# Expert layer of a two-block model: from split-precision items to plain fp32 on four column groups

## What was changed

Every item is done in plain fp32, with its tokens in groups of 32 columns, and items are sized by load.

- Places by rank hold 96 (expert 0), 160, 96, 96, 96, 64, 32 and 32 tokens; up to five spare items of 96. The order is 96, 32, 160 with 32, 96, 96, 64, 96, where the last runs in a loop that takes the spare ones too; the rest is written out without loops.
- An item's tokens are parts of 64 or 32. A part of 64 takes two of the four column groups for each half of the block's columns: four groups in turn, twice as many matmuls as before for the same columns. A part of 32 has the even and odd rows of the contraction in different groups, and DVE adds the two sums (`both_rows`).
- The items of 160 and 32 are one group: block by block of up columns, first the large, then the small; then the large one's down products, then the small one's.
- The splits of weights, tokens and inner values are gone, with `w_hi`, `w_lo`, `h_hi`, `h_lo`, `x_hi`, `x_lo`, `he_hi`, `he_lo`. The space gives five more places for halves: 12 instead of 7. SP waits until PE has used the half 12 before.
- Token copies go over ACT alone. `gather` is plain fp32. `scatter` takes the two row halves of each part apart, as they hold different columns.
- In the last up block, of 512 columns, a matmul streams 256 columns, and there are twice as many for each half.

```diff
-LIGHT_CAP = 64
-N_HEAVY, N_LIGHT = 5, 3
-SPARE = 4
+SPARE = 5
+PLACE_CAPS = (96, 160, 96, 96, 96, 64, 32, 32)
+SPARE_CAP = 96
+SLOT_PLACE = (0, 6, 1, 7, 2, 3, 5, 4)
+HALVES, UP_HALVES = 42, 28
+PLACES = 12
+LARGE, MIDDLE, LOW, SMALL = (64, 64, 32), (64, 32), (64,), (32,)
...
+GROUPS = (one(0, MIDDLE, (0, 1), (2, 3), (4, 5), (6, 7)),
+          one(1, SMALL, (0,), (2,), (4,), (7,)),
+          Group(2, (LARGE, SMALL), (0, 1, 6, 6), (2, 3, 7, 7), (4, 5, 4, 5), (0, 1, 6, 7), (2, 3, 4, 5), (0, 1, 2, 3), (3, 3, 6, 2), 4),
+          Group(4, (MIDDLE,), (2, 3), (0, 1), (4, 5), (6, 7), (0, 1, 4, 5), (2, 3), (2, 2), 2),
+          one(5, MIDDLE, (0, 1), (2, 3), (4, 5), (6, 7)),
+          one(6, LOW, (0,), (2,), (4,), (6,), put_parts=2))
+LAST = one(7, MIDDLE, (0, 1), (2, 3), (4, 5), (6, 7))
...
+                        for q in own:
+                            _, pw, _, slot0 = parts[q]
+                            to = (grp.up3 if mat else grp.up1)[q]
+                            for i, k in enumerate(ks):
+                                for b in range(2):
+                                    moving = w[:, i, width * b:width * b + width]
+                                    if pw == 64:
+                                        for tg in range(2):
+                                            r = 64 * b + 32 * tg
+                                            mm = pe.matmul(psum[r:r + 32, to, 0:width], x_full[:, k, slot0 + 32 * tg:slot0 + 32 * tg + 32],
+                                                           moving, start=(k == 0), stop=(k == KT - 1))
+                                    else:
+                                        r = 32 * b + 64 * (k % 2)
+                                        mm = pe.matmul(psum[r:r + 32, to, 0:width], x_full[:, k, slot0:slot0 + 32],
+                                                       moving, start=(k < 2), stop=(k >= KT - 2))
...
+            def scatter(flushed, n_parts, banks):
+                pe.wait_ge(s_ye_sb, 2 * flushed)
+                pe.wait_ge(s_put_sb, flushed)
+                for j in range(4):
+                    for p in range(n_parts):
+                        for half in range(2):
+                            rows = slice(64 * half, 64 * half + 64)
+                            mm = pe.matmul(psum[:, banks[2 * half + j // 2], T * (j % 2):T * (j % 2) + T],
+                                           ye[p][rows, j * P:(j + 1) * P], putT[rows, p, :],
+                                           start=(p == 0), stop=(p == n_parts - 1))
...
-                    if light is None:
-                        dve.wait_ge(s_split_hi, QUARTERS * it + q + 1)
-                        dve.tensor_tensor(w_lo[:, q % SPLIT, :], quarter_of(q), w_hi[:, q % SPLIT, :].bitcast(F32), ALU.subtract
-                                          ).then_inc(s_split_lo, 1)
...
+            def both_rows(to, b, width):
+                dve.tensor_copy(cross_sum[0:64, to, 0:width], psum[64:128, b, 0:width])
+                dve.drain()
+                return dve.tensor_tensor(cross_sum[0:64, to, 0:width], psum[0:64, b, 0:width], cross_sum[0:64, to, 0:width], ALU.add)
```

More of the change, by code:

```diff
@@ L69 @@
 UP_BLOCKS = -(-D_EXPERT // UP_WIDE)
[L70 to L93, removed]
+HALVES, UP_HALVES = 42, 28
+PLACES = 12
+def up_half(m):
+    block, r = divmod(m, 8)
+    if block < UP_BLOCKS - 1:
+        return block, r // 4, [2 * (r % 4), 2 * (r % 4) + 1]
+    return block, r // 2, [4 * (r % 2) + k for k in range(4)]
+def block_halves(block):
+    return 8 if block < UP_BLOCKS - 1 else 4
@@ new lines, with before, events_of, crosses_of @@
+LAST = one(7, MIDDLE, (0, 1), (2, 3), (4, 5), (6, 7))
+TAIL = (0, 1, 4, 5, 2, 3, 6, 7)
+FLUSH_AT, ADD_AT, PUT_AT, PUT_SB_AT, SELECT_AT, GATHER_AFTER = 1, 3, 4, 5, 12, 5
+def before(count, n=len(GROUPS)):
+    return sum(count(g) for g in GROUPS[:n])
+def events_of(g):
+    return UP_BLOCKS * len(g.parts())
+def crosses_of(g):
+    return UP_BLOCKS * len(g.small_parts())
+def halves_of(g):
+    return HALVES * len(g.members)
+STATIC_HALVES = before(halves_of)
+LOOP_PLACES = [(STATIC_HALVES + j) % PLACES for j in range(7)]
@@ L96 @@
+STATIC_USES = [len(range(p, STATIC_HALVES, PLACES)) for p in range(PLACES)]
 ADA_BANKS = (4, 5)
@@ L130, in landed, with landed2 @@
     return 16 * sum(parts(m) for m in range(n % RING, n + 1, RING))
+def landed2(n):
+    return 16 * sum(parts(m) for m in range(n % RING, N_FIRST, RING)) + 16 * (n // RING + 1)
 QUARTER, SPLIT = SLOT // 4, 4
-QUARTERS, UP_QUARTERS = 4 * PER_EXPERT, 4 * UPS
 HALF = SLOT // 2
[L139 to L157, removed]
 FU_PAIR = 4
@@ L755, in _, with half @@
[L755 to L762, removed]
+            def half(e, m, p, count):
+                place = half_place(p)
+                if m < UP_HALVES:
+                    block, mat, ks = up_half(m)
+                    w = A["o_exp_w3" if mat else "o_exp_w1"][0, e]
+                    dst = place.rearrange("p (k n) -> p k n", k=len(ks))
+                    src = cols(w, UP_WIDE * block, 2 * sub_block(block), (P * ks[0], P * ks[-1] + P))
+                else:
+                    at = 256 * (m - UP_HALVES)
+                    dst = place
+                    src = A["o_exp_w2"][0, e, at:at + 256, :].rearrange("(p two) n -> p (two n)", two=2)
+                if count is not None:
+                    sp.wait_ge(s_half_used, count)
+                sp.dma_start(dst, src).then_inc(place_in[p], 16)
@@ L1936, in _ @@
                 dve.memset(slot_place[:, t:t + 1], float(place))
-            for t in range(N_ITEMS + 1):
-                heavy = t < N_EXPERTS and SLOT_PLACE[t] < N_HEAVY
-                dve.memset(heavy_off[:, t:t + 1], float(LIGHT_CAP) if heavy else 0.0)
             dve.wait_ge(s_small_in, 64)
```

759 lines of the change are left out of this document (421 added, 338 removed).

## The computation

```python
D_FF, N_EXPERTS, TOP_K, D_EXPERT = 2816, 8, 2, 3584

def _swiglu(h, w1, w3, w2):
    return (jax.nn.silu(h @ w1) * (h @ w3)) @ w2

def _moe(h, router, w1, w3, w2):            # h: 256 tokens x 1024
    logits = (hf @ router).astype(jnp.float32)
    top_v, top_i = lax.top_k(logits, TOP_K)
    top_w = jax.nn.softmax(top_v, axis=-1)
    gates = jnp.sum(jax.nn.one_hot(top_i, N_EXPERTS) * top_w[..., None], axis=-2)
    for e in range(N_EXPERTS):
        y = y + gates[:, e:e + 1] * _swiglu(hf, w1[e], w3[e], w2[e])
```

## The kernel as it stood

| | |
|---|---|
| median of 3 runs (range) | 2447.69 us (2445.62 to 2450.97) |
| profiled execution, span | 2444.9 us |
| TensorE busy | 2300.5 us (94%) |
| VectorE busy | 1315.6 us (54%) |
| ScalarE busy | 968.4 us (40%) |
| read from HBM | 577.57 MB |

### One profiled run, no edit

How to read it: one execution, slowest core, us unless ns; L and a number is a source line. 1 busy time by engine, 2 the same in 40 slices (tenths; PEclk the granted TensorE clock), 3 DMA queues, 4 the chain that set the end, 5 groups by cost and what they waited for, 6 DMA issues and landing times.

```text
span 2444.9 us, 30631 instructions
## 1 busy us (share of the span) xinstructions
PE 2300.5 (94%) x11294; PEld 1681.8 (69%) x11294; DVE 1315.6 (54%) x1999; ACT 968.4 (40%) x1410; POOL 57.2 (2%) x93
## 2 busy tenths in 40 slices
PE   6999899999889799999999999999999999999997
PEld 3557688888445688358735888887333678788997
DVE  4796532345224588129714989896111367634554
ACT  4124322244214376028514878785000233403443
POOL 0000000000040000000000000000000300000000
PEclk8999999999999899999999999999999999999999
DMA  9893323322220399999899999898999422224441
GB/s 385 330 356 102 98 78 102 103 95 74 67 76 34 105 341 341 378 416 371 336 397 413 377 339 364 330 372 326 404 412 411 175 103 104 104 104 163 182 172 52
DMA packets 170926, 580.12 MB, mean 237 GB/s; under 512 B 7744, under 2 KB 32448, under 8 KB 148032
## 3 DMA queue, kind: packets, MB, share of 16 engines
q1 hardware_dynamic: 170672, 578.12, 62.8%
q0 software_dynamic: 144, 0.52, 0.1%
HBM read 577.57 MB, written 1.05 MB: 237 GB/s over the span
## 4 chain that ended last, share of the span: by engine, by line
PE 79%; DVE 8%; DMA 7%; DVEq 3%; issue 2%; ACT 1%; SPq 0%; ACTq 0%
PE psum L818 16%; PE psum L819 16%; PE psum L820 16%; PE psum L811 14%; DMA ring<-in_o_exp_w 6%; PE psum L1192 5%; PE psum L1206 3%; DVE region L2017 2%; PE psum L834 1%; DVEq L2020 1%; PE psum L1159 1%; PE psum L1149 1%; DVE region_r L2346 1%; DVE rstd L1875 1%; PE psum L1146 1%
## 5 line engine op out<-in xcount | busy, mean ns | idle before, releaser
L818 PE MATMUL psum<-region_r 128*128 128x512 f32 (+1 forms) x2072 | 768.6, 371 | 41.2 <-DVE region_r L2346 14.6
L819 PE MATMUL psum<-region_r 128*128 128x512 f32 (+1 forms) x1976 | 720.1, 364 | 0.0
L820 PE MATMUL psum<-region_r 128*128 128x512 f32 (+1 forms) x1976 | 719.8, 364 | 0.0
L818 PEld LDWEIGHTS psum<-region_r 128*128 128x128 f32 x2072 | 395.1, 191 | 122.3 <-issue 31.3
L2346 DVE TENSOR_TENSOR region_r<-ring,region_r 128x1024 fp32r<-128x1024 f32 x360 | 433.0, 1222 | 58.5 <-ACT region_r L1697 40.9
L1697 ACT ACTIVATE region_r<-ring 128x1024 fp32r<-128x1024 f32 x360 | 380.0, 1061 | 136.4 <-PE psum L820 118.2
L820 PEld LDWEIGHTS psum<-region_r 128*128 128x128 f32 x1976 | 376.2, 190 | 59.7
L819 PEld LDWEIGHTS psum<-region_r 128*128 128x128 f32 x1976 | 376.8, 191 | 56.0
L1192 PE MATMUL psum<-ring,region 128*64 128x512 f32 x768 | 200.6, 600 | 16.6 <-DMA ring<-in_o_exp_w 16.5
L811 PE MATMUL psum<-H,ring 128*128 128x256 f32 (+1 forms) x656 | 155.4, 394 | 6.1 <-ACT H L1485 6.1
L811 PE MATMUL psum<-region,ring 128*128 128x256 f32 (+1 forms) x592 | 140.4, 398 | 12.6 <-DVE region L2158 9.6
(11 more groups left out here) (356 smaller groups left out, 2138.5 us busy)
## 6 DMA issues: line engine op xcount, KB each, us to landing
ring<-in_o_exp_w SPq DMA_DIRECT2D x324, 1024.0 KB, 7.6
H<-in_o_exp_w SPq DMA_DIRECT2D x54, 1024.0 KB, 7.5
ring<-in_w_ada SPq DMA_DIRECT2D x24, 2048.0 KB, 10.2
ring<-in_w_ff SPq DMA_DIRECT2D x16, 2048.0 KB, 8.1
ring<-in_e_ffn_w SPq DMA_DIRECT2D x22, 1024.0 KB, 7.8
ring<-in_w_in SPq DMA_DIRECT2D x10, 2048.0 KB, 8.0
region<-in_e_w_in SPq DMA_DIRECT2D x4, 2048.0 KB, 14.9
ring<-in_e_ffn_w SPq DMA_DIRECT2D x4, 2048.0 KB, 7.9
```

The lines of the kernel that those rows point to most:

```text
L818: pe.matmul(out, a_hi, b_hi, start=first, stop=False)
L819: pe.matmul(out, a_hi, b_lo, start=False, stop=False)
L820: mm = pe.matmul(out, a_lo, b_hi, start=False, stop=last)
```

## A guess before measuring

The prediction took TensorE to bound heavy items and DMA light ones. Start at 843 plus a 916 us stage gave 1759 for 1904.2, -145; +1 at the end: 2447.7 - 144 = 2304 us, 8-in-10 range 2286 to 2365.

## Timing with the edit

Change in run time: -6.1%.

| | before | after |
|---|---|---|
| median, us (range; runs) | 2447.79 (2445.62 to 2450.97; 4) | 2299.10 (2296.02 to 2299.23; 4) |
| ratio, 95% interval | | 0.939 (0.9376 to 0.9403) |
| profiled execution, span | 2444.9 | 2297.4 |

The change takes 148.7 us off; 144 were forecast. The time lies inside the range of 2286 to 2365.

What follows compares the result with a forecast made beforehand.

Steps and rivals of the forecast that it cites:

- Rival D: Expert stage: a load over its place brings a ninth item, of 96 tokens; +125 us, 2429; chance 1%.
- 0.1073 us a record: Expert products: price of one matmul record in the four-column-group form, read from a 3.64 us burst in the ada stage.
- Rival C: Expert products: weight loads not hidden in a long stream, 0.135 us a record; +186 us, 2490; chance 7%.
- Rival A: Last up block: 256-column records don't halve in time; +21 us, 2325, or +69, 2373; chance 12% beyond the forecast's band.
- DMA at 2.545 us a half: Expert weight transfers: each 1 MiB half costs 2.545 us, at 412 GB/s, when DMA sets the pace.
- Rival B: Expert stage: DMA falls short, 3.0 us a half, 972 us instead of 916; 2360 us in all; chance 9%.
- Halves ahead at a light item: Start of the 32-token and 64-token items: 8.5 halves already landed, so DMA needs 85.3 us for the rest.
- The pair, 237.5 and 2 of waits: Items of 160 and 32 done together: 237.5 us of TensorE work plus 2 us for waits; DMA needs 214.
- Scatter, 0.153 a record: Scatter in each item: 32 records at 0.153 us, 4.9 us, with bounds of 0.107 and 0.216 a record.
- Clock, 3.2 us twice: Low granted TensorE clock after waits: 3.2 us added at the first item and 3.2 after the 32-token one.
- The 64 item: Item of 64 tokens: 84.3 us on TensorE, 85.3 on DMA; the larger was taken.
- Start at 843: Start of the expert stage: first product at 843 us instead of 850.15, 7 us gained.

Runs made afterwards that it cites:

- e3_ninth: Changed kernel with 128 instead of 160 tokens in the large place, so 5 tokens go to a ninth item of 96: 2399.19 us.
- e2_apart: Changed kernel with the items of 160 and 32 done one after the other instead of block by block: 2338.73 us.
- e5_wide: Changed kernel with its second item, of 32 tokens, done as one of 64 with twice the products: 2295.21 us.
- e6_before_eight: Kernel before the change with its spare ninth item left out, so 5 tokens miss one expert's contribution: 2337.11 us.
- e4_two64: Changed kernel with parts of 64 tokens on two column groups of 64 instead of four of 32: 2355.36 us.

## Afterwards

### Why the prediction was right

The likeliest case came in: 2299.1 us for a forecast of 2304. By its steps:

- **Eight items.** 336 transfers. Rival D, a ninth item, did not occur; e3_ninth shows what it would have cost, 127.8 us for the item itself.
- **0.1073 us a record.** A half of a 96-token item took 2.574 us, which is 24 records at 0.1073, to the end of the stage. Rival C (0.135 a record, loads not hidden, slower than before) is excluded.
- **Short records by columns, 0.054.** In the 64 item's last up block 32 records of 256 columns took 1.73 us (1593.95 in the chain), 0.054 each. Rival A is excluded.
- **DMA at 2.545 us a half.** 408 to 411 GB/s whenever DMA set the pace, and in e3_ninth for 84 halves in a row. Rival B is excluded: the lower rates of the TensorE-bound items (343 to 366 GB/s) are places not yet free, as had been argued; e2_apart shows it at 259 GB/s. An estimated 949 us by the rate that the Trainium skill ("DMA: Bandwidth & Descriptors", Specifications) states would have been 40 us too long.
- **Halves ahead at a light item: forecast 8.5, with 7 and 12 as bounds.** By the issues and landings in the trace, 9 halves had landed unused at the first product of the 32 item, with 2 more in flight; at its end 1 had. So 34 landed in its 86.4 us. At the 64 item it was 8 and 1, so 35 landed in 87.6 us. The 7.6 us for a transfer in flight held where TensorE sets the pace; the median of 10.8 in the page is that of all halves, also those that queue in the items that DMA bounds.
- **The pair, 237.5 and 2 of waits.** 240.8 from first product to first product, with 1.7 us of TensorE idle in it and 2.0 lost to a low clock at its start (below). That leaves 237.1.
- **Scatter, 0.153 a record: mis-sized.** It measured 0.114 (32 in 3.65 us, 64 in 7.11), near the lower bound of 0.107. The two row halves overlap almost wholly. The price came from a mean over eight bursts of four records, and each such burst took 0.61 us:

```profile
1980.18 0.61 PE L1299 MATMUL psum<-region 64*128 64x256 f32 x4
```

  That is 0.153 a record with the end of every short burst in it; a stream of 32 pays the end once. The error is 1.2 us an item, 2.7 after the pair, and 1.2 at the end, where the last scatter took 3.72 us as before instead of 4.9.
- **Clock, 3.2 us twice: there, but 2.9 and 2.0, and the first in another place.** The first item's products ran at a granted clock of 1.00 and took 119.7 us, not 123.2. The low clock lay ahead of them, in the gather: it had fallen to 0.50 at about 839, after TensorE had been busy for 1.4 of 3.6 us, and the 32 records took 6.73 us. The same 32 for another item of 96 take 3.81 in the middle of the stage (1396.89), at 1.00. After the 32 item, in which TensorE had waited for halves, the clock was 0.50 for the pair's first 4 us: the first 32 records of L1298 took 5.58 us, the next 32 took 3.62.

```profile
839.60:846.40 6.80, 6.73 (x32) 6.57 (x32) 5.21 (x30) 0.00 (x0) 0.00 (x0) 0.54 0.13 51
1396.90:1400.70 3.80, 3.80 (x40) 3.71 (x40) 0.00 (x0) 0.00 (x0) 0.00 (x0) 1.00 1.02 410
```

```profile
1053.45 5.58 PE L1298 MATMUL psum<-region 128*32 128x512 f32 x32 [0.72 <-DMA region<-in_o_exp_w]
...
1059.71 3.62 PE L1298 MATMUL psum<-region 128*32 128x512 f32 x32
```

- **The 64 item: two limits close together.** 84.3 us on TensorE and 85.3 on DMA were forecast, and the larger taken; 84.8 and 87.6 were measured. The 35 halves that landed in it take up to 35 x 2.545 = 89 us, and so account for it alone. That TensorE's own work so close to the limit adds something isn't shown: in e5_wide TensorE was busy for 91.0 us of the second item's 92.9, and the item was no longer for it.
- **Start at 843: 4.3 us too early.** The first product came at 847.3. All that stands ahead of the stage was 3.1 us later in this profiled execution. The gather began 1.5 us earlier against the router than before, where 1.3 were forecast. It then took 6.73 us, where 4 to 5 were forecast: that is the low clock, which the prediction had put into the first item. Before, this gather ran at 1.00 and took 3.76 us.
- **VectorE's and ScalarE's new work: hidden, as forecast.** In the 96-token items VectorE is busy for 19 us and TensorE for all of the time.

Start +4.3, stage -7.3, end -0.3: -3.3 on the profiled execution's 2301. So about 3 us of the start's error and 3 of the stage's are one and the same thing in the wrong place, and cancel. The chance given to a slower kernel, 6%, doesn't follow from the rivals either: only half of C's 7% leads there.

The prediction did not say how the gain splits. The runs do, in one order: 110 us by the item saved (old products), 45 by the five places (new products), and the rest, start included, 7 us the other way. In the other order the item is worth 100.

### What to carry to other kernels

Count the bytes before the instructions: where each item must bring 42 MiB, an item less is worth up to 42 x 2.55 = 107 us where DMA bounds it, and e6_before_eight got 110 with the old products. Let work that TensorE bounds and work that DMA bounds take turns by blocks, rather than one behind the other (40 us here), and give the transfers enough places to run ahead into the DMA-bound stretch (45 us for five more). Keep one form of matmul throughout a loop: each change between column tilings cost 0.144 us, 56 us in all in e4_two64. Take a price from a burst as long as the one that it is meant for.

### What the runs showed of the hardware

- **An issue takes long while the transfers queue up.** At 836.17, before the stage, an issue of 1 MiB takes 0.37 us; in the 32 item the chain of the changed kernel passes through SP's own queue, with issues of 1.99 us. They did not hold DMA back: from 1020 to 1050 it moved 420 GB/s, and the half issued at 1027.80 landed 25.5 us later, the time of ten transfers at 2.55.

```profile
836.17 0.37 SPq L830 DMA_DIRECT2D H<-in_o_exp_w  x1
```

```profile
1022.33 1.99 SPq L830
...
1024.50 1.99 SPq L830
...
1027.80 25.52 DMA region<-in_o_exp_w
```

```profile
1020.00:1050.00 30.00, 23.07 (x136) 8.03 (x132) 0.00 (x0) 1.92 (x5) 0.00 (x0) 0.78 1.01 420
```

- **What a low granted clock costs depends on what bounds the stretch.** Stretches at 0.63 to 0.66 in an item that DMA bounds, and 36 us of further products that lift the clock to 1.00 there, change no time that can be measured. The gather that opens the stage, on which everything waits, takes 6.73 us at 0.54, and such a gather takes 3.81 at 1.00.
- **One core alone held 406 to 411 GB/s** over each whole item or pair that DMA bounds. The Trainium skill ("HBM Reference", Specifications) says that 358 GB/s is a core's share when both cores of a pair stream, and that one alone goes well above it. The trace agrees with the second part; no run here shows two cores.
- **Four column groups and two give the same rate by columns of output**, with the loads hidden in both (0.13 and 0.14 us of 0.43).
